# Reordering the softmax, variance and value steps of a hybrid attention mixer around its output projection

### Which function is being tuned?

```python
def diff_moba_mixer(x, w_in, lam, subln, w_out, lambda_init, rope_d, rope_m):
    h = x @ w_in                                  # dq, dk, dv, mq, mk, mv
    dq, dk, mq, mk = (apply_rope(...) for each)
    # differential heads: w = softmax(q1 k1) - lam_full * softmax(q2 k2)
    a = rms_norm(w @ dv, subln) * (1.0 - lambda_init)
    # plain heads
    b = softmax(mq mk / sqrt(128)) @ mv
    return concatenate([a, b], axis=-1) @ w_out
x = layer_norm(DEEPNORM_ALPHA * x + mix, ...)
x = layer_norm(DEEPNORM_ALPHA * x + sqrelu_mlp(x, ...), ...)
```

### What was edited?

Nothing is computed differently; instructions change places in the queues of three engines. TensorE: the value product of unit 5 and the scores of unit 7 move from the gap after the first tile of the output projection to before it, and the later turns and value products move one gap earlier. ScalarE: both channel evictions of a pass come before the softmax, and the last evictions change order. VectorE: in passes 4 and 6 the weighing comes before the variance; at the end the maxima of unit 6 come before the rotation of unit 7, and the variance of unit 4 comes after the maxima of unit 7.

```diff
--- before.py
+++ after.py
@@ -1937,27 +1937,26 @@
                 rotate(u)
                 values(u - 3)
             turn(5)
+            values(5)
+            scores(7)
 
             pe.wait_ge(hy_raw, 16)
-            pe.wait_ge(hy_roped, 8)
             pe.wait_ge(ml_sq_r, 8 + 3)
 
             def beside_out(c):
                 if c == 0:
-                    values(5)
                     sums(2)
-                    scores(7)
+                    turn(6)
                 elif c == 1:
-                    turn(6)
+                    values(6)
+                    turn(7)
                 elif c == 2:
                     spread(0)
                     spread(1)
-                    values(6)
-                    turn(7)
+                    values(7)
                 elif c == 3:
                     sums(3)
                     spread(2)
-                    values(7)
                 elif c == 4:
                     spread(3)
 
@@ -1971,12 +1970,13 @@
             act.wait_ge(hy_lam_in, 1)
             act.activation(hy_l2[:, 2:4], hy_l2[:, 0:2], ACT.Exp).then_inc(hy_lam_r, 1)
 
-            def channels(u, a):
-                act.wait_ge(tiles_used, hy_tile(u) + a + 1)
-                if u >= 2:
-                    act.wait_ge(hy_roped, u - 1)
-                act.activation(hy_x[:, u % 2, a], ps[:, 4 + a, 0:T], ACT.Copy).then_inc(hy_raw, 1)
-                high(hy_tile(u) + a + 3)
+            def channels(u):
+                for a in range(2):
+                    act.wait_ge(tiles_used, hy_tile(u) + a + 1)
+                    if u >= 2:
+                        act.wait_ge(hy_roped, u - 1)
+                    act.activation(hy_x[:, u % 2, a], ps[:, 4 + a, 0:T], ACT.Copy).then_inc(hy_raw, 1)
+                    high(hy_tile(u) + a + 3)
 
             def soft(u):
                 kind, h, n = UNITS[u]
@@ -2020,34 +2020,31 @@
                 act.wait_ge(ml_var_r, 2 + j + n)
                 act.activation(hy_stat[:, 1, 2 * j:2 * j + 2 * n], hy_stat[:, 0, 2 * j:2 * j + 2 * n], ACT.Sqrt).then_inc(ml_std_r, 1)
 
-            for u in range(2):
-                channels(u, 0)
-                channels(u, 1)
+            channels(0)
+            channels(1)
             highs_act(HY_V + 3, 8)
             act.wait_ge(tiles_used, HY_V + 8)
             for tb in range(TB):
                 act.activation(hy_v[:, tb], ps[:, 2 * tb:2 * tb + 2, :].rearrange("p a b -> p (a b)"), ACT.Copy).then_inc(hy_vr, 1)
-            channels(2, 0)
-            channels(2, 1)
+            channels(2)
             soft(0)
             for u in range(3, 8):
-                channels(u, 0)
+                channels(u)
                 soft(u - 2)
-                channels(u, 1)
                 turned_w(u - 3)
                 outs(u - 3)
             turned_w(5)
+            outs(5)
             soft(6)
-            outs(5)
+            soft(7)
             high(HY_O + 3)
-            soft(7)
             root(0, 3)
             turned_w(6)
+            outs(6)
             high(HY_O + 4)
+            turned_w(7)
             scaled_high(0)
             scaled_high(1)
-            outs(6)
-            turned_w(7)
             high(HY_O + 5)
             root(3, 1)
             scaled_high(2)
@@ -2167,18 +2164,17 @@
                     unscaled_rest(u - 4)
                 rotated(u - 1)
                 rests(2 * u + 11)
+                weigh(u - 3 if u == 3 else u - 2)
                 if u in (4, 6):
                     variance((u - 4) // 2)
-                weigh(u - 3 if u == 3 else u - 2)
                 rests(2 * u + 12)
                 if u == 3:
                     weigh(1)
-                elif u == 7:
-                    rotated(7)
                 maxima(u - 1)
-            variance(2)
+            rotated(7)
             unscaled_rest(5)
             maxima(7)
+            variance(2)
             weigh(6)
             weigh(7)
             rstd(0, 3)
```

### What does the profiler show before the change?

The page is one execution under the profiler, slowest core; times in us unless marked ns, Lnnn a source line. Parts: engine busy times, 40 slices in busy tenths (PEclk is TensorE's granted clock), DMA queues, the critical chain, the costliest instruction groups (busy, mean ns, idle before and its releaser), DMA issues.

```text
span 2752.8 us, 48336 instructions
## 1 busy us (share of the span) xinstructions
PE 2607.2 (95%) x17006; PEld 2380.2 (86%) x17006; DVE 2049.6 (74%) x3775; ACT 1517.1 (55%) x2637; POOL 403.5 (15%) x212
## 2 busy tenths in 40 slices
PE   4889999999999998889999999999999999999898
PEld 3779999999888887879999999888888889888897
DVE  5778987888888875568987888666666776667766
ACT  3455547766565655455547766665554444463443
POOL 3107830000000002607820000000000101002000
PEclk9999999999999998999999999999999999999999
DMA  5744564444788873414564444555555345542553
GB/s 204 272 153 161 182 216 154 146 145 147 254 281 275 283 254 123 155 57 161 184 222 147 146 146 146 184 193 195 193 191 183 109 167 186 174 153 86 183 187 133
DMA packets 134714, 490.74 MB, mean 178 GB/s; under 512 B 15520, under 2 KB 15608, under 8 KB 134272
## 3 DMA queue, kind: packets, MB, share of 16 engines
q1 hardware_dynamic: 131904, 480.31, 52.4%
q0 software_dynamic: 2624, 7.92, 0.8%
HBM read 487.12 MB, written 1.06 MB: 177 GB/s over the span
## 4 chain that ended last, share of the span: by engine, by line
PE 77%; DVE 15%; DMA 3%; ACT 3%; issue 2%; POOL 0%; SPq 0%; DVEq 0%; ACTq 0%
PE ps L221 68%; DVE arena L1437 4%; PE ps L1223 4%; DMA weight_ring<-in_stream 3%; ACT arena L374 1%; DVE weight_split L246 1%; ACT weight_split L237 1%; PE ps L570 1%; DVE arena L562 1%; DVE arena L1440 1%; DVE arena L1406 1%; PE ps L2325 1%; PE ps L1195 0%; PE ps L1635 0%; DVE arena L1391 0%
## 5 line engine op out<-in xcount | busy, mean ns | idle before, releaser
L221 PE MATMUL ps<-hT_split,weight_split 128*128 128x256 f32 x9984 | 1276.5, 287 | 33.4 <-DVE hT_split L398 15.6
L221 PEld LDWEIGHTS ps<-hT_split,weight_split 128*128 128x128 f32 x9984 | 1236.1, 194 | 45.6 <-issue 32.4
L246 DVE TENSOR_TENSOR weight_split<-weight_ring,weight_split 128x1024 fp32r<-128x1024 f32 x652 | 796.5, 1223 | 366.5 <-ACT weight_split L237 363.8
L237 ACT ACTIVATE weight_split<-weight_ring 128x1024 fp32r<-128x1024 f32 x800 | 847.8, 1060 | 268.9 <-PE ps L221 166.0
L221 PE MATMUL ps<-weight_split,hidden_split 128*128 128x512 f32 x3948 | 914.4, 391 | 7.2 <-DVE hidden_split L1489 3.6
L221 PEld LDWEIGHTS ps<-weight_split,hidden_split 128*128 128x128 f32 x3948 | 736.6, 188 | 160.1 <-issue 7.7
L246 POOL TENSOR_TENSOR weight_split<-weight_ring,weight_split 128x1024 fp32r<-128x1024 f32 x148 | 363.5, 2462 | 438.3 <-ACT weight_split L237 385.4
L1319 ACT ACTIVATE hidden_split<-arena 128x256 fp32r<-128x256 f32 (+1 forms) x256 | 176.5, 689 | 256.8 <-PE ps L221 256.7
L1311 ACT ACTIVATE arena<-ps 128x256 f32<-128x256 f32 (+18 forms) x248 | 126.8, 511 | 113.5 <-PE ps L221 113.2
L221 PE MATMUL ps<-weight_split,hT_split 128*128 128x512 f32 x660 | 159.2, 398 | 9.1 <-DVE weight_split L246 4.9
L1489 DVE TENSOR_TENSOR hidden_split<-arena,hidden_split 128x256 fp32r<-128x256 f32 x256 | 161.2, 630 | 0.0
(11 more groups left out here) (344 smaller groups left out, 1729.7 us busy)
## 6 DMA issues: line engine op xcount, KB each, us to landing
weight_ring<-in_stream SPq DMA_DIRECT2D x912, 512.0 KB, 3.3
x<-in_x SPq DMA_DIRECT2D x1, 1024.0 KB, 5.0
arena<-mlstm_m_rows POOLq DMA_DIRECT2D x1, 1024.0 KB, 7.3
arena<-in_ln_mix_g POOLq DMA_DIRECT2D x2, 512.0 KB, 4.8
arena<-in_ln_mix_b POOLq DMA_DIRECT2D x2, 512.0 KB, 6.8
arena<-in_ln_ffn_g POOLq DMA_DIRECT2D x2, 512.0 KB, 4.0
arena<-in_ln_ffn_b POOLq DMA_DIRECT2D x2, 512.0 KB, 5.7
out<-x SPq DMA_DIRECT2D x2, 512.0 KB, 2.6
```

Source lines behind the costliest of these rows:

```text
L221: mm = pe.matmul(out_, stationary(s_part), moving(m_part), start=start and n == 0, stop=stop and n == 2, skip_group_check=True)
L237: act.activation(wsplit[:, n % SPLITS, HIGH, :], ring[:, slot(POS[n]), :], ACT.Copy).then_inc(high_ready, 1)
L246: eng.tensor_tensor(w[:, REST, :], ring[:, slot(POS[n]), :], w[:, HIGH, :].bitcast(fp32), ALU.subtract).then_inc(split_ready, 1)
```

### What were the times without the change?

| what | value |
|---|---|
| time, median of 3 runs | 2757.45 us (2754.62 to 2759.34) |
| profiled execution, its own time | 2754.62 us |
| profiled execution, span of its trace | 2752.8 us |
| TensorE busy | 2607.2 us (95%) |
| VectorE busy | 2049.6 us (74%) |
| ScalarE busy | 1517.1 us (55%) |
| mean granted TensorE clock | 0.978 |

### What did the forecast say?

The mixer's projections were taken as bound by TensorE, so only new waits count: 5.8 (passes 4 and 6) + 0.3 (odd passes) + 3.4 (end) = 9.5 us on 2757.45, giving 2767.0 us, range 2761 to 2771.

### What happened to the run time?

Change in run time: +0.62%.

The change made the kernel slower: 2775.36 us (median of four runs, 2772.95 to 2780.43) against 2757.18 us beside it, a ratio of 1.0062 with a 95% interval of 1.0047 to 1.0077, which is 17 us (13 to 21). The ratio takes in all 18 runs of the changed kernel (2768.77 to 2780.43 us); the quotient of the two medians alone would be 1.0066. Slower was forecast, 2767.0 us with a range of 2761 to 2771; the measured time lies above it.

What follows compares the result with a forecast made beforehand.

Steps and rivals of the forecast that it cites:

- the loop's waits: In passes 3 to 7: 5.8 us lost in passes 4 and 6 together, some 0.3 us in the odd passes.
- all TensorE work was entered with its duration from before: Across the hybrid mixer: all work stays in place and moves only in the queues, so only new waits count.
- the waits in passes 4 and 6: Value products of units 1 and 3 wait for the later variance: 2.9 us lost in each, together 5.8.
- the end: First output tile: rotation of unit 7 2.67 us later, weighing about 1.3, scores 0.6, about 1.2 back: net 3.4 us.
- the later weighing of unit 5: Ahead of the first output tile: adds about 1.3 us to the delay at the end.
- The strongest way to the other side: Mixer: later softmax hides in gaps, value product fills 1.47 us wait; 2756.0 us; chances 0.04 faster, 0.10 within 0.2%.

### Why the prediction had the direction and the loop's waits, but too small a sum

**The main cause of the measured outcome** is waiting of TensorE that the new order creates (3.00 us twice, for a variance queued behind the weighing, and 3.32 and 3.93 us around the first output tile), and a second price for it: behind the waits the same matmuls run for some time at half the clock. In the stage that was changed, from the mixer's first scores to the layer norm behind its output projection, the profiled execution lost 20.43 us, 11.09 by idle time of TensorE and 9.34 by longer busy time for the same work, at a mean granted clock of 0.89 instead of 1.00. With only the order in the loop changed the stage was 13.48 us longer than before, with only the order around the output projection 7.22. Filling these four waits in large part with useless matmuls shortened the stage from 109.30 to 102.62 us, and brought two pairs of column tiles from 7.48 and 7.87 us back to 6.00 without starting the first of them earlier. This shows that the longer busy time comes from the idle time ahead of it, not from operands or banks.

**The step that failed: all TensorE work was entered with its duration from before.** The prediction held that all work stays in place, so that only new waits count, and its +9.5 us (2767.0 us) is a sum of waits. Idle time did grow by 11.09 us, near that sum. What was left out was the clock, worth 9.34 us in the profiled execution. The kernel before showed the sign some microseconds later: around the layer norm, where TensorE waits 2.36, 0.94 and 3.39 us, its granted clock from 2208.85 to 2217.12 us is 0.50. The Trainium skill, page "TensorE: Matmul & The Clock Gate", section "Part 1: The HAM clock gate (the "warmup" mystery)", says that the throttled clock is the default and that activity releases it, with levels of 1.2 and 2.4 GHz. The trace agrees: granted 1.00 ahead of the first long wait and 0.77, 0.72, 0.60 and 0.56 over the tiles behind the four longest new waits (3.00, 3.00, 3.32 and 3.93 us).

**Right: the waits in passes 4 and 6.** The prediction said that the softmax behind both channel evictions, with VectorE's variance behind its weighing (the scaling of the softmax weights), delays the value products of units 1 and 3 by 2.9 us each, as they overwrite the PSUM bank from which the variance is read. The trace has a wait of 3.00 us in each, both released by the variance. With only the variance put back ahead of the weighing, the waits were 1.24 us, the clock behind them 1.00, and the stage 8.54 us shorter.

**Not foreseen: the variance's move costs something only beside the softmax's.** With the later variance alone the stage was 0.17 us longer and the kernel's time unchanged (ratio 0.9999, 0.9988 to 1.0010), because the weighing moved into a gap of VectorE; with the later softmax alone it was 6.01 us longer; with both 13.48 us. Weighing fits ahead of the variance only while the softmax comes early.

**Too small: the end.** A net 3.4 us was forecast for the steps around the output projection, by one path: the scores of unit 7 now stand ahead of the first output tile and wait for a rotation that stands behind the maxima of unit 6. With these steps alone changed the stage was 7.22 us longer, 3.78 of it idle and 3.44 busy time. That the idle part is near the forecast is partly luck. Ahead of the first output tile, on the forecast's path, idle time grew by 1.67 us (0.81 and 2.33 instead of 1.47); with the loop changed as well the 2.33 were 3.32, 0.99 more, where 1.3 was forecast for the later weighing of unit 5. Another 2.04 us came where none was forecast, ahead of the turn of unit 6 (the transposing of its weights), which waited 3.93 us instead of 1.89. TensorE before the change:

```profile
2182.80 0.55 PE L1875 MATMUL ps<-ident,arena 128*128 128x128 f32 x3 [1.89 <-DVE arena L2122]
```

There the sums of squares of unit 4 came at 2176.91 us and an output tile at 2177.83 us, ahead of this turn. Now the turn stands directly behind those sums, and the variance that reads them and the weighing of unit 6, behind it in VectorE's queue, have to end first. This is read from the rows; no run moved the turn alone. The clock made the rest: the first two output tiles took 4.02 and 4.59 us instead of about 3.00.

**The strongest way to the other side did not come about.** It held that the engines run far enough ahead to hide the later softmax, and that a value product fills the wait of 1.47 us ahead of the first output tile. The later softmax alone, with all else in the old order, cost 6.01 us. The value product that moved ahead of that tile waited 0.81 us itself, and the scores behind it another 3.32.

Open: the stage's 20.43 us, with 9.34 us for the clock in it, come from one execution of each kernel, while the timed runs put the whole loss at 17 us (13 to 21). How much of the clock's price falls on an average execution was not measured. In the kernel with the fillings the second output tile still took 4.58 us, and what would keep its clock was not tried.

### What carries over to other kernels?

When a reordering makes a dense TensorE stage wait, price the wait twice: its own length, and the work behind it at the lower clock; here, in one execution, 11.09 us of new idle time brought 9.34 us of longer matmuls. Read for each wait which instruction releases it and what stands ahead of that instruction in its in-order queue: a small step (0.16 us for the variance) that frees a bank must not be queued behind long work that waits for another engine. Judge moves together, since a move that only fills a gap (0.17 us alone) can lie on the critical path when another move closes the gap.

### What was not expected of the hardware?

What the clock did behind a wait did not follow from that wait's length alone. In the changed stage it stayed at 1.00 behind waits of 1.24 us (the whole change with the variance put back) and of 1.89 us (kernel before). Behind 2.47 us (later softmax alone) an output tile took 4.58 us instead of 3.00, and so did one behind 2.04 us with 2.03 us of filling just ahead of it. But two waits of 3.00 us in the changed kernel were followed by 7.48 and 7.87 us for the same 48 matmuls. And some 1000 us earlier, where the two kernels do not differ, one and the same wait went both ways, here in the kernel before:

```profile
1083.09 3.79 PE L591 MATMUL ps<-ident,mods 128*128 128x128 f32 x16 [2.71 <-ACT arena L374]
```

And in the changed kernel:

```profile
1085.77 2.05 PE L591 MATMUL ps<-ident,mods 128*128 128x128 f32 x16 [2.74 <-ACT arena L374]
```

Over the 5.90 us that start with these matmuls (from 1083.10 and 1085.80 us) the granted clock is 0.50 in the first and 1.00 in the second. So the price of a wait differs between executions, and the 9.34 us is that of one.

One instruction of VectorE on the way to the turn of unit 6 is some 1.4 to 2 us longer than its like in all eight traces. With the new order around the output projection it is in the weighing of unit 6, where two operations take 2.70 or 2.71 us together and 0.75 us in other units; with the old order it is in the maxima of unit 7 (1.57 to 1.59 us against 0.17). In each of the traces a weight split on GpSimd runs at the same time, in the changed kernel these two:

```profile
2193.25 2.34 POOL L246 TENSOR_TENSOR weight_split<-weight_ring,weight_split 128x1024 fp32r<-128x1024 f32 x1 [111.58 <-ACT weight_split L237]
...
2193.43 2.70 DVE L2119 SCALAR_TENSOR_TENSOR arena<-arena 128x128 f32<-128x128 f32 x2
```

With the old order the long instruction ends 0.03 us after the split (2181.03 and 2181.00 us in the kernel before), with the new order the two operations end some 0.55 us after it. That points to the split as what holds VectorE up, but no run moved the split, so it is not shown. In the changed kernel the 1.95 us more (2.70 - 0.75) lie within the wait of 3.93 us ahead of the turn of unit 6.
